# Two units of a modulation matrix moved from attention to routing, the first expert loads placed behind the first fetched rows, and gate products moved to GpSimd

## The chip, the cores and the metric

The kernel runs on one core of a Trainium2 chip. TensorE (PE) multiplies, VectorE (DVE) and ScalarE (ACT) work on tiles, GpSimd (POOL) does some elementwise work and issues the gathers and scatters, SyncE's queue (SP) issues the loads of all weights. The metric is the device time of one execution in microseconds; lower is better.

## What is computed

Two layers of a transformer block for 512 latent tokens and 256 context tokens, model width 1024, all in float32. Each layer has a modulation (a vector times a 1024 x 6144 matrix, for latents and context), a mixer of three kinds of attention, and a feed-forward part in which each of 16 experts chooses its tokens. The latter and the frame, cut to what matters here:

```python
def expert_choice_ffn(h, w_router, w_gate, w_up, w_down):
    cap = CAPACITY_FACTOR * n // N_EXPERTS
    aff = softmax(h @ w_router)
    g, idx = lax.top_k(aff.transpose(0, 2, 1), cap)
    xs = h[bidx, idx]
    hid = silu(xs @ w_gate) * (xs @ w_up)
    y = (hid @ w_down) * g[..., None]
    return zeros_like(h).at[bidx, idx].add(y)

for l in range(DEPTH):
    mod = silu(c) @ w_mod[l] + b_mod[l]      # split into sh_a, sc_a, gt_a, sh_f, sc_f, gt_f
    ...
    x = x + gt_a * rms_norm(mix @ w_out[l], g_post_a)
    h = modulate(rms_norm(x, g_pre_f), sh_f, sc_f)
    x = x + gt_f * rms_norm(expert_choice_ffn(h, ...), g_post_f)
```

Layer 0 does all of it for the context tokens as well; layer 1 only for the latents, and its result x is the output.

## The kernel before

All weights come as one stream of units of 128 x 4096 floats (2 MB). SP loads them in a fixed order: in front of the experts into a ring of four slots (`load`, line 427), where unit n waits until unit n-4 has been used (`used`). The order in layer 0 is: four modulation units, five of the input projection, `MOD_GLA[0]` (two modulation units), `MOD_ATT` (twelve), two of the output projection, `MOD_ROUTE` (four), and then six units per expert. The 24 modulation units, 12 per layer, are all multiplied during layer 0, in places where PE has something else to wait for.

The order of each engine is written out by hand, engine by engine. On PE, `mod_rows` (line 1615) multiplies one modulation unit with the two vectors, eight matmuls of 128 x 512 that add into a bank; `mod_cols` (line 1626) folds a finished group of units (`MOD_GROUPS`) to columns, after ScalarE has copied the bank (`modrow`, line 742), and DVE adds the bias (`mod_out`, line 1059).

**The first attention** (`attend`) is a software pipeline over pairs of heads, three pairs deep. The first twelve pairs are those of the context tokens (`CTX_PAIRS`). In step p PE does `mods(p)` (one unit of `MOD_ATT` while p < 12), turns the probabilities of pair p-2 (line 1837), multiplies the scores of pair p (line 1823), then the values of pair p-3 (line 1871) and a turn of the reciprocals (line 1874). DVE copies the turned probabilities (line 1237), scales an output (line 1265), and takes the maxima of the scores (line 1222) up to line 1226.

**The first routing** (`route`): PE multiplies the router (line 1989) and sums to logits (line 1994), then one modulation unit while DVE and ScalarE make the affinities, turns these (line 2001), writes the gates of this half into rows (line 1918), and multiplies three more modulation units. Meanwhile DVE finds the top tokens of each expert in eight rounds (lines 1447 to 1449) and hands back values and indices, which PE turns (lines 2010 and 2012). From them DVE makes lists of rows (`rows_l`, `rows_c`), and POOL fetches the first pair of experts' rows from memory (`fetch`, lines 581 and 583, counted by `xs_rows`). PE fills this time with ten products nobody reads, `keep_busy(10)` (line 1983), and then turns the rows (lines 2025 and 2030).

**The experts** (`ffn`): up products for latents (line 2089) and context (line 2097) on units 0 to 3 of an expert, down products (lines 2172 and 2179) on units 4 and 5. In the first expert the order is latents of unit 0, context of units 0 and 1, latents of units 1, 2 and 3. Six slots hold the units; in layer 0 SP issues the first expert's loads at line 464. Loads 0 and 1 go as soon as the last users of their ring slots are done, and `if l == 0 and j == 2` puts load 2, and all behind it, behind the first fetch.

**The end** (`post_last`, line 1398): for each of four tiles of 128 tokens DVE adds the last experts' part to the accumulator (`last_add`, line 1406, ACC in SBUF plus a bank of PSUM), takes a reciprocal (line 1412), multiplies with the reciprocal and the gate row `GROW_F[0]` into `GAIN_X` (line 1413), and adds that to X (line 1415). ScalarE takes the squares of each accumulated tile. SP stores each tile (line 497). POOL's last work before is `x_again`, four loads of X.

## Time and profile before

| what | before |
|---|---|
| median of 3 runs | 1984.68 us (1984.42 to 1984.73) |
| the profiled execution, its own time | 1987.76 us |
| its span | 1986.0 us |
| mean granted TensorE clock | 0.979 |
| PE busy | 1852.5 us, 93% of the span |
| PE weight loads | 878.1 us, 44% |
| DVE busy | 518.4 us, 26% |
| ACT busy | 457.9 us, 23% |
| POOL busy | 158.0 us, 8% |
| DMA, mean over the span | 272 GB/s, 540.82 MB |

The profile is one execution. Its span runs from the first to the last instruction; the execution's own time has a little around it, and the runs without a profile are a little shorter. Busy shares are averages over stages with different limits: in the experts of layer 1 the DMA engines move about 427 GB/s throughout, in those of layer 0 PE works without a gap, and in the attentions and routings the engines wait for one another by turns.

### The profile page before, as it was taken

Reading aid. Unit: us, or ns where it says so; the run is one execution under the profiler, and the core shown is the slowest. Engines: PE = TensorE matmul, PEld = TensorE weight load, DVE = VectorE, ACT = ScalarE, POOL = GpSimd, SP = SyncE. Lnnn points to the kernel's source line nnn. Section 1 sums busy time; section 2 is a strip of 40 time slices with the busy share of each in tenths; the row PEclk is TensorE's granted clock in tenths of the full one; section 3 lists DMA queues with packets and bytes.
Section 4 is the critical chain, followed back from the end, with each engine's and each line's share of the span. In section 5 each row is a group of like instructions: output and inputs, shape, how many; then the busy total and the mean of one; then the engine's idle time right before and its main releaser. Section 6 shows DMA issues by size and latency. Waiting matters only on the chain.

```text
span 1986.0 us, 28060 instructions
## 1 busy us (share of the span) xinstructions
PE 1852.5 (93%) x12106; PEld 878.1 (44%) x12106; DVE 518.4 (26%) x1178; ACT 457.9 (23%) x961; POOL 158.0 (8%) x225
## 2 busy tenths in 40 slices
PE   4999999999899999999999999989987998888886
PEld 2555555864333333333333555568642332233322
DVE  2020576742410000000002403467433110011113
ACT  4132123533311101110112404135331111111012
POOL 0000011110011111111111000021010000000000
PEclk8999999999899999999999999999998999999998
DMA  9311187012599999999999412130159999999996
GB/s 405 132 43 54 36 355 297 23 65 85 217 357 396 414 404 410 399 418 400 411 410 374 167 43 85 43 149 23 44 192 381 426 426 426 427 427 426 427 427 249
DMA packets 54028, 540.82 MB, mean 272 GB/s; under 512 B 6528, under 2 KB 8704, under 8 KB 22960
## 3 DMA queue, kind: packets, MB, share of 16 engines
q1 hardware_dynamic: 36704, 488.82, 59.2%
q0 software_dynamic: 17088, 50.67, 7.8%
q8 instruction: 69, 1.13, 0.2%
q14 instruction: 23, 0.19, 0.0%
q10 hardware_dynamic: 144, 0.01, 0.0%
HBM read 515.75 MB, written 23.72 MB: 272 GB/s over the span
## 4 chain that ended last, share of the span: by engine, by line
PE 81%; DMA 12%; DVE 5%; ACT 2%; issue 1%; SPq 0%; DVEq 0%; ACTq 0%
PE ps L2089 17%; PE ps L1691 10%; PE ps L2172 9%; PE ps L1924 7%; PE ps L1668 6%; PE ps L2097 6%; DMA ring<-in_wstream 5%; DMA work<-in_wstream 3%; DMA big<-in_wstream 3%; PE ps L1871 3%; PE ps L2179 3%; PE ps L2042 2%; PE ps L1844 1%; PE ps L1615 1%; PE ps L1660 1%; PE ps L1837 1%
## 5 line engine op out<-in xcount | busy, mean ns | idle before, releaser
L2089 PE MATMUL ps<-ring,work 128*32 128x512 f32 (+1 forms) x2560 | 342.6, 596 | 12.8 <-DMA ring<-in_wstream 10.2
L1528 DVE TENSOR_TENSOR work<-glao,ps 128x512 f32<-128x512 f32 x31 | 21.3, 687 | 772.8 <-ACT glao L940 399.5
L2089 PEld LDWEIGHTS ps<-ring,work 128*32 128x32 f32 (+1 forms) x2560 | 104.6, 116 | 242.7 <-issue 228.6
L1691 PE MATMUL ps<-hT,ring 128*128 128x512 f32 (+1 forms) x592 | 208.6, 511 | 3.5 <-issue 2.1
L2172 PE MATMUL ps<-big,work 128*32 128x512 f32 (+1 forms) x1216 | 163.5, 598 | 2.1 <-ACT work L900 2.1
L1691 PEld LDWEIGHTS ps<-hT,ring 128*128 128x128 f32 x592 | 112.9, 192 | 97.1 <-issue 87.1
L1924 PE MATMUL ps<-ring,hT 128*128 128x512 f32 x320 | 138.8, 592 | 0.0
L2097 PE MATMUL ps<-ring,work 128*32 128x512 f32 x1024 | 118.9, 594 | 0.0
L1668 PE MATMUL ps<-ring,hT 128*128 128x384 f32 (+3 forms) x384 | 110.9, 451 | 0.0
L2089 PE MATMUL ps<-big,work 128*64 128x512 f32 x384 | 86.6, 595 | 15.0 <-DMA big<-in_wstream 15.0
L1924 PEld LDWEIGHTS ps<-ring,hT 128*128 128x128 f32 x320 | 60.4, 191 | 72.2 <-issue 72.2
L755 ACT ACTIVATE work<-ps,work 128x512 f32<-128x512 f32 (+2 forms) x120 | 80.1, 669 | 50.6 <-DVE work L1228 24.2
L1668 PEld LDWEIGHTS ps<-ring,hT 128*128 128x128 f32 x384 | 70.5, 190 | 39.5 <-issue 15.3
L2172 PEld LDWEIGHTS ps<-big,work 128*32 128x32 f32 (+1 forms) x1216 | 44.4, 115 | 89.5 <-issue 83.1
L1222 DVE TENSOR_REDUCE work<-ps 128x2 f32<-128x1024 f32 (+2 forms) x60 | 70.9, 1181 | 17.3 <-PE ps L1820 16.3
L1871 PE MATMUL ps<-work,big 128*64 128x128 f32 x928 | 63.9, 279 | 5.4 <-DVE hT L1265 5.4
L949 ACT ACTIVATE glao<-ps 128x512 f32<-128x512 f32 x16 | 9.6, 597 | 239.1 <-PE ps L2089 239.1
L2097 PEld LDWEIGHTS ps<-ring,work 128*32 128x32 f32 x1024 | 32.1, 110 | 69.8 <-issue 69.8
L688 ACT ACTIVATE big<-ps 128x512 f32<-128x512 f32 (+1 forms) x41 | 20.8, 508 | 181.7 <-PE ps L1691 178.2
L940 ACT ACTIVATE glao<-ps 128x512 f32<-128x512 f32 x15 | 9.0, 597 | 230.7 <-PE ps L2089 230.7
L2089 PEld LDWEIGHTS ps<-big,work 128*64 128x64 f32 x384 | 27.0, 137 | 73.3 <-issue 54.4
L2179 PE MATMUL ps<-big,work 128*32 128x256 f32 x1024 | 58.2, 379 | 0.0
(330 smaller groups left out, 2177.3 us busy)
## 6 DMA issues: line engine op xcount, KB each, us to landing
ring<-in_wstream SPq DMA_DIRECT2D x150, 2048.0 KB, 16.8
big<-in_wstream SPq DMA_DIRECT2D x68, 2048.0 KB, 18.7
hT<-in_wstream SPq DMA_DIRECT2D x12, 1024.0 KB, 30.8
work<-in_wstream SPq DMA_DIRECT2D x12, 1024.0 KB, 33.4
x_kept<-big POOLq DMA_DIRECT2D x14, 512.0 KB, 3.5
big<-x_kept POOLq DMA_DIRECT2D x12, 512.0 KB, 5.5
work<-in_nat_bias POOLq DMA_DIRECT2D x32, 128.0 KB, 2.4
xn_lat<-big POOLq DMA_DIRECT2D x8, 512.0 KB, 3.8
```

Source lines behind the costliest of these rows:

```text
L755: S.activation(PR[2 * (q % 2) + j][:, 0:nl + CTX], head_scores(q, nl)[:, j, :], ACT.Exp, bias=st["neg"][:, j:j + 1], scale=SCALE, accum_ou ...
L1222: link(V.reduce_max(st["max"], head_scores(p, nl), AX))
L1528: V.tensor_tensor(HIDL, SGL, bank(1), ALU.mult).then_inc(sem("hid"), 1)
L1668: last = T.matmul(bank(n % 4, k_), hTv[:, kc, t * P:(t + 1) * P], v[:, kc, 0:k_], start=kc == 0, stop=kc == KC - 1)
L1691: last = T.matmul(bank(n % 4, tn), uw[:, j * D + kc * P:j * D + kc * P + P], hTv[:, kc, t0:t0 + tn], start=kc == 0, stop=kc == KC - 1)
L1871: T.matmul(PV[HD * i:HD * i + HD, :], values(kind, h + i, keys[i][j], local), PTP[q % 2][:, i, j * P:(j + 1) * P], start=j == 0, stop=j == ...
L1924: return T.matmul(bank(2 * (i % 2) + j), hTv[:, kc, t * P:(t + 1) * P], u[:, kc, :], start=kc == 0, stop=kc == KC - 1)
L2042: last = T.matmul(ob, PT_L[half][:, t * P:(t + 1) * P], YL[half], start=True, stop=True)
L2089: last = T.matmul(bank(m)[r:r + block, :], XST[:, kc, e, b:b + block], gate_up[j][kk][:, m * D + h * 512:m * D + (h + 1) * 512], start=kc ...
L2097: last = T.matmul(bank(2)[32 * g:32 * g + 32, :], XST[:, kc, e, CAP_L:CW], gate_up[j][kk][:, g * 512:(g + 1) * 512], start=kc == 0, stop=k ...
L2172: last = T.matmul(bank(6 if ctx_too else 3)[r:r + block, :], HT[:, kc, b:b + block], down[j][kc % 4 // 2][:, kc % 2, h * 512:(h + 1) * 512 ...
L2179: last = T.matmul(bank(4, D // 4)[32 * g:32 * g + 32, :], HT[:, kc, CAP_L:CW], down[j][kc % 4 // 2][:, kc % 2, g * (D // 4):(g + 1) * (D / ...
```

## The change

It has four parts. `MOD_ATT` loses its last two units, 16 and 17, to the front of `MOD_ROUTE`, which now has six; so the last two context pairs of the first attention have no `mod_rows`, the output projection's units come two places earlier in the stream, and in the first routing one unit stands behind the logits as before, three behind the gate rows, and two, with the fold, behind the turns of the picked values and indices. `keep_busy(10)` becomes `keep_busy(4)` there. SP waits for the first fetched rows in front of expert load 0 instead of load 2. At the end POOL multiplies each accumulated tile with the gate row into one of two buffers (`GAINED`), and DVE multiplies that with the reciprocal and adds X in one operation; for the last tile in two halves, each stored on its own.

```diff
@@ -39,9 +39,9 @@
 CTX_PAIRS = NCT * (NAT_H + SWA_H) // 2
 ATT_ENDS = [CTX_PAIRS // 2, CTX_PAIRS]
 MOD_GLA = [[4, 5], [22, 23]]
-MOD_ATT = list(range(6, 18))
-MOD_ROUTE = list(range(18, 22))
-MOD_GROUPS = [(0, 4), (4, 6), (6, 12), (12, 18), (18, 22), (22, 24)]
+MOD_ATT = list(range(6, 16))
+MOD_ROUTE = list(range(16, 22))
+MOD_GROUPS = [(0, 4), (4, 6), (6, 12), (12, 16), (16, 22), (22, 24)]
 
 IN_AT = [MOD_EARLY, 0]
 OUT_AT = [IN_AT[0] + IN_UNITS + len(MOD_GLA[0]) + len(MOD_ATT), 0]
@@ -243,6 +243,8 @@
         take(2 * D)
 
         SQUARES, GAIN_X = w(tokens_at, D), w(tokens_at + D, D)
+        GAINED = [GAIN_X, w(tokens_at + KC * 3 * CW, D)]
+        assert KC * 3 * CW >= 2 * D and tokens_at + KC * 3 * CW + D <= outputs_at
         GROW_F = [w(picked_at + D, D), w(picked_at, D)]
         RPART = w(outputs_at, TOK)
         COLS_L, PART, SROWS = v3(take(4 * PAIRS), 4), take(2), take(2 * NE)
@@ -453,7 +455,7 @@
             for l in range(DEPTH):
                 last = FFN_AT[l] - 1
                 for j in range(SLOTS):
-                    if l == 0 and j == 2:
+                    if l == 0 and j == 0:
                         sp.wait_ge(sem("xs_rows"), fetched(l, 1))
                     if j < RING:
                         s = (j + FFN_TURN[l]) % RING
@@ -494,8 +496,14 @@
                         load(n)
             for t in range(NLT):
                 sp.wait_ge(sem("x_ready"), t + 1 + (DEPTH - 1) * NLT)
-                sp.dma_start(out[t * P:(t + 1) * P, :], X[:, t, :]).then_inc(sem("stored"), 16)
-            sp.wait_ge(sem("stored"), 16 * NLT)
+                if t + 1 < NLT:
+                    sp.dma_start(out[t * P:(t + 1) * P, :], X[:, t, :]).then_inc(sem("stored"), 16)
+                else:
+                    for h in range(2):
+                        c = slice(h * D // 2, (h + 1) * D // 2)
+                        sp.wait_ge(sem("x_ready"), t + 1 + h + (DEPTH - 1) * NLT)
+                        sp.dma_start(out[t * P:(t + 1) * P, c], X[:, t, c]).then_inc(sem("stored"), 16)
+            sp.wait_ge(sem("stored"), 16 * (NLT + 1))
 
 
         @block.gpsimd
@@ -637,6 +645,11 @@
                     for i in range(1, PAIRS):
                         fetch_next(i)
                     x_again()
+                    for i, t in enumerate(tiles(l)):
+                        if i >= 2:
+                            pool.wait_ge(sem("x_ready"), i - 1 + l * NLT)
+                        pool.wait_ge(sem("acc"), LAST_ACC + i + 1)
+                        pool.tensor_tensor(GAINED[i % 2], ACC[:, t, :], GROW_F[0], ALU.mult).then_inc(sem("gained"), 1)
 
         @block.scalar
         def _(act):
@@ -1410,10 +1423,11 @@
                 for i, t in enumerate(ts):
                     dve.wait_ge(sem("psq"), i + 1 + before("psq", l, "f"))
                     link(V.reciprocal(rs[:, t:t + 1], ss[:, t:t + 1]))
-                    link(V.scalar_tensor_tensor(GAIN_X, ACC[:, t, :], rs[:, t:t + 1], GROW_F[0], ALU.mult, ALU.mult))
                     dve.wait_ge(sem(f"x_rows{t}"), X_AGAIN[l])
-                    V.tensor_tensor(X[:, t, :], X[:, t, :], GAIN_X, ALU.add).then_inc(sem("x_ready"), 1)
-                    dve.wait_ge(sem("x_ready"), t + 1 + l * NLT)
+                    dve.wait_ge(sem("gained"), i + 1)
+                    for a in range(0, D, D if i + 1 < len(ts) else D // 2):
+                        c = slice(a, a + (D if i + 1 < len(ts) else D // 2))
+                        V.scalar_tensor_tensor(X[:, t, c], GAINED[i % 2][:, c], rs[:, t:t + 1], X[:, t, c], ALU.mult, ALU.add).then_inc(sem("x_ready"), 1)
                     if i + 2 < len(ts):
                         last_add(i + 2)
 
@@ -1779,7 +1793,7 @@
                     if l == 0 and p == ATT_ENDS[1]:
                         pe.wait_ge(sem("mod_out"), 3)
                         mod_cols(3, MODROW, bank(5))
-                    if l == 0 and p < CTX_PAIRS:
+                    if l == 0 and p < len(MOD_ATT):
                         mod_rows(MOD_ATT[p], bank(2 if p < ATT_ENDS[0] else 5))
 
                 def operands(p):
@@ -2002,15 +2016,18 @@
                 last.then_inc(sem("affT"), 1)
                 gate_rows(l, "f")
                 if l < DEPTH - 1:
-                    for n in MOD_ROUTE[1:]:
+                    for n in MOD_ROUTE[1:4]:
                         mod_rows(n, bank(0))
-                    mod_cols(4, SGL, bank(1))
                     pe.wait_ge(sem("grow_out"), 1 + before("grow_out", l, "f"))
                 pe.wait_ge(sem("vals"), 1 + l * PER["vals"])
                 T.transpose(bank(4, m), VALW[0:m, :], ident[0:m, 0:m]).then_inc(sem("pickedT"), 1)
                 pe.wait_ge(sem("picked"), 1 + l * PER["picked"])
                 T.transpose(bank(5, m), IDXW[0:m, :], ident[0:m, 0:m]).then_inc(sem("pickedT"), 1)
-                keep_busy((10, 5)[l])
+                if l < DEPTH - 1:
+                    for n in MOD_ROUTE[4:]:
+                        mod_rows(n, bank(0))
+                    mod_cols(4, SGL, bank(1))
+                keep_busy((4, 5)[l])
 
             def ffn(l):
                 ctx_too = l < DEPTH - 1
```

PE at the last two context pairs of the first attention, up to the fold of group 3. Before (1615 is `mod_rows`, 1626 the fold):

```order
L1615 MATMUL ps<-ring,silu_c 32x512 x8
L1837 MATMUL ps<-cst,work 128x128 x4
L1823 MATMUL ps<-big 128x256 x2
L1871 MATMUL ps<-work,big 64x128 x4
L1874 MATMUL ps<-cst,work 128x128
L1615 MATMUL ps<-ring,silu_c 32x512 x8
L1837 MATMUL ps<-cst,work 128x128 x4
L1823 MATMUL ps<-big 128x256 x2
L1871 MATMUL ps<-work,big 64x128 x4
L1874 MATMUL ps<-cst,work 128x128
L1626 MATMUL ps<-cst,work 128x6x2 x4
```

and with the change (1629 and 1640 are their new lines):

```order
L1851 MATMUL ps<-cst,work 128x128 x4
L1837 MATMUL ps<-big 128x256 x2
L1885 MATMUL ps<-work,big 64x128 x4
L1888 MATMUL ps<-cst,work 128x128
L1851 MATMUL ps<-cst,work 128x128 x4
L1837 MATMUL ps<-big 128x256 x2
L1885 MATMUL ps<-work,big 64x128 x4
L1888 MATMUL ps<-cst,work 128x128
L1640 MATMUL ps<-cst,work 128x4x2 x4
```

Both pairs have lost their eight matmuls with the ring's unit, and the fold takes four columns of units where it took six.

SP's queue from the last modulation units of the attention to the first expert's six loads (427, now 429, is `load`; 464, now 466, the expert loads 0 to 5). Before:

```order
L427 DMA ring<-in_wstream 128x4096 [waits modrow] x14
L427 DMA ring<-in_wstream 128x4096 [waits wo] x2
L464 DMA ring<-in_wstream 128x4096 [waits modrow] x2
L464 DMA ring<-in_wstream 128x4096 [waits modrow,xs_rows]
L464 DMA ring<-in_wstream 128x4096 [waits modrow]
L464 DMA big<-in_wstream 128x4096 [waits x_saved]
L464 DMA big<-in_wstream 128x4096
```

and with the change:

```order
L429 DMA ring<-in_wstream 128x4096 [waits modrow] x12
L429 DMA ring<-in_wstream 128x4096 [waits wo] x2
L429 DMA ring<-in_wstream 128x4096 [waits modrow] x2
L466 DMA ring<-in_wstream 128x4096 [waits modrow,xs_rows]
L466 DMA ring<-in_wstream 128x4096 [waits modrow] x3
L466 DMA big<-in_wstream 128x4096 [waits x_saved]
L466 DMA big<-in_wstream 128x4096
```

The last two loads of line 429 are the modulation units that stood in the attention; the wait for `xs_rows` has moved from the third expert load to the first.

PE in the first routing, from the turn of the affinities to the turn of the first rows (2001, 2010, 2012, 1983, 2025 are now 2015, 2023, 2025, 1997, 2042). Before:

```order
L2001 MATMUL ps<-cst,work 80x128 x2
L1918 MATMUL ps<-cst,gcol 128x128 x16
L1615 MATMUL ps<-ring,silu_c 32x512 x24
L1626 MATMUL ps<-cst,glao 128x4x2 x4
L2010 MATMUL ps<-cst,work 128x80
L2012 MATMUL ps<-cst,work 128x80
L1983 MATMUL ps<-cst 128x512 x10
L2025 MATMUL ps<-cst,big 128x128 x8
L2030 MATMUL ps<-cst,big 128x64 x8
```

and with the change:

```order
L2015 MATMUL ps<-cst,work 80x128 x2
L1932 MATMUL ps<-cst,gcol 128x128 x16
L1629 MATMUL ps<-ring,silu_c 32x512 x24
L2023 MATMUL ps<-cst,work 128x80
L2025 MATMUL ps<-cst,work 128x80
L1629 MATMUL ps<-ring,silu_c 32x512 x16
L1640 MATMUL ps<-cst,glao 128x6x2 x4
L1997 MATMUL ps<-cst 128x512 x4
L2042 MATMUL ps<-cst,big 128x128 x8
```

Two units and the fold stand between the turns of the picks and the filler, where only ten filler products stood.

DVE at the end, tiles 0 and 1 from the first reciprocal. Before:

```order
L1412 RECIPROCAL small<-small 128x1 [waits psq]
L1413 SCALAR_TENSOR_TENSOR work<-hT,small,work 128x1024 [waits dve_chain]
L1415 TENSOR_TENSOR big<-big,work 128x1024 [waits x_rows0,dve_chain]
L1406 TENSOR_TENSOR hT<-hT,ps 128x1024 [waits comb,x_ready]
L1412 RECIPROCAL small<-small 128x1 [waits psq]
L1413 SCALAR_TENSOR_TENSOR work<-hT,small,work 128x1024 [waits dve_chain]
L1415 TENSOR_TENSOR big<-big,work 128x1024 [waits x_rows1,dve_chain]
L1406 TENSOR_TENSOR hT<-hT,ps 128x1024 [waits comb,x_ready]
```

and with the change:

```order
L1425 RECIPROCAL small<-small 128x1 [waits psq]
L1430 SCALAR_TENSOR_TENSOR big<-work,small,big 128x1024 [waits gained,x_rows0,dve_chain]
L1419 TENSOR_TENSOR hT<-hT,ps 128x1024 [waits comb]
L1425 RECIPROCAL small<-small 128x1 [waits psq]
L1430 SCALAR_TENSOR_TENSOR big<-work,small,big 128x1024 [waits gained,x_rows1,dve_chain]
L1419 TENSOR_TENSOR hT<-hT,ps 128x1024 [waits comb]
```

The gate product of line 1413 is gone, the combined operation waits for POOL's `gained`, and the next addition no longer waits for `x_ready`.

## Rows read from the trace of the kernel before

**Rows 1.** page, section 4: the chain that ended last, by engine
```profile
PE 81%; DMA 12%; DVE 5%; ACT 2%; issue 1%; SPq 0%; DVEq 0%; ACTq 0%
```

**Rows 2.** chain of waits, one context pair of the first attention: start, us, what
```profile
285.74 0.66 PE ps L1871 x8
286.66 1.85 PE ps L1615 x16
288.51 0.60 PE ps L1837 x4
290.41 0.66 PE ps L1871 x8
```

**Rows 3.** timeline of DVE, its first and last operation of that pair
```profile
289.14 0.69 DVE L1237 COPY work<-ps 128x512 f32<-128x512 f32 x1 [2.21 <-PE ps L1837]
291.44 0.16 DVE L1226 TENSOR_TENSOR work<-prm,work 128x2 f32<-128x2 f32 x1
```

**Rows 4.** chain of waits, first routing: one unit's products; the ten filler products
```profile
527.89 3.55 PE ps L1615 x16
544.70 10.51 PE ps L1983 x20
```

**Rows 5.** windows: stretch, us, busy (PE, PEld, DVE, ACT, POOL), PEclk, DMA share, GB/s
```profile
544.30:548.20 3.90, 3.90 (x6) 1.84 (x7) 3.34 (x27) 0.00 (x0) 1.02 (x1) 0.50 0.00 0
557.80:559.60 1.80, 0.00 (x0) 0.00 (x0) 1.77 (x8) 0.00 (x0) 1.05 (x2) 1.00 1.02 437
994.00:1027.00 33.00, 33.00 (x336) 11.67 (x332) 3.49 (x10) 6.13 (x14) 2.74 (x2) 1.00 1.02 416
```

**Rows 6.** timeline of SP's queue: the loads behind the first rows
```profile
553.03 0.81 SPq L464 DMA_DIRECT2D ring<-in_wstream  x2
553.88 1.16 SPq L464 DMA_DIRECT2D big<-in_wstream  x2
```

**Rows 7.** DMA, us to landing: loads issued at 553.03, 553.41, 553.88 and 554.36
```profile
ring<-in_wstream SPq DMA_DIRECT2D x1, 2048.0 KB, 7.7
...
ring<-in_wstream SPq DMA_DIRECT2D x1, 2048.0 KB, 14.2
big<-in_wstream SPq DMA_DIRECT2D x1, 2048.0 KB, 21.0
...
big<-in_wstream SPq DMA_DIRECT2D x1, 2048.0 KB, 25.4
```

**Rows 8.** chain of waits, PE in the first expert of layer 0
```profile
559.67 3.64 PE ps L2089 x32
566.75 10.34 PE ps L2089 x96
582.32 1.72 PE ps L2172 x16
593.37 3.43 PE ps L2089 x32
```

**Rows 9.** timeline of DVE, last stage: first addition; last gate product and sum
```profile
1966.83 1.22 DVE L1406 TENSOR_TENSOR hT<-hT,ps 128x1024 f32<-128x1024 f32 x1 [13.57 <-PE ps L2237]
1980.37 1.28 DVE L1413 SCALAR_TENSOR_TENSOR work<-hT,small,work 128x1024 f32<-128x1024 f32 x1
1981.69 1.23 DVE L1415 TENSOR_TENSOR big<-big,work 128x1024 f32<-128x1024 f32 x1
```

**Rows 10.** DMA issues at the end: the stores of the output
```profile
out_x<-big SPq DMA_DIRECT2D x4, 512.0 KB, 2.6
```

**Rows 11.** timeline of POOL: gate products in the two layers
```profile
275.28 3.44 POOL L552 TENSOR_TENSOR glao<-glao,big 128x1536 f32<-128x1536 f32 x1
...
1312.17 2.35 POOL L552 TENSOR_TENSOR glao<-glao,big 128x1024 f32<-128x1024 f32 x1
```

**Rows 12.** DVE's line 1228: an operation beside POOL's; all twenty, min/median/max ns
```profile
275.85 2.90 DVE L1228 TENSOR_SCALAR work<-work 128x2 f32<-128x2 f32 x1
...
L1228 DVE TENSOR_SCALAR work<-work x20: 168/169/2896, 272.9 to 1391.2; 128x2 f32<-128x2 f32 x20
```

## The prediction

> **What bounds the kernel now.** I read first the chain that ended last. It is TensorE (PE) for 81% and DMA for 12% [rows 1]; the DMA part lies in layer 1's experts, so a delay in front of those moves them as a whole. Then I followed the chain through the three stretches that the change touches.
>
> In the first attention the chain runs round a loop of PE and VectorE (DVE), once per pair of heads. From one pair's value products at 285.74 to the next at 290.41 are 4.67 us, and in them lie one unit's modulation products, 1.85 us, in series with the turn of the probabilities, 0.60 us [rows 2]. DVE's work of that pair goes from 289.14 to 291.60, 2.46 us [rows 3]. So a pair is held by PE's own list, not by DVE and not by a load.
>
> In the first routing PE ends with ten filler products, 10.51 us [rows 4], and then turns the first fetched rows. SP issues the expert loads 2 and 3 as soon as those rows are there, at 553.03 and 553.41, and loads 4 and 5 behind them [rows 6]. Loads 0 and 1 had been issued before and were there. In the experts of layer 0 PE is busy for 33.00 of 33.00 us [rows 5]: a delay at their start is not made up.
>
> At the end DVE alone works through four tiles: an addition of 1.22 us, a gate product of 1.28 us and a sum of 1.23 us each [rows 9], from 1966.83 to 1982.92.
>
> **The change, attention.** Pairs 10 and 11 lose their modulation products: 2 x 1.85 us. Without them a pair would take 4.67 - 1.85 = 2.82 us, still above DVE's 2.46, so nothing takes their place and I take the whole **-3.7 us**. Both ends: if DVE and the handovers held the pair at 3.3 us it would be -2.7; more than 3.7 nothing supports. The stream's order stays in the same four slots, so the two output units simply arrive two places earlier, and PE wants them only after the attention.
>
> **The change, routing, PE's side.** The unit after the logits and the three after the affinities are as many as before. Two units and the fold now stand behind the picked rows, and six filler products are gone. The clock was 0.50 in the 3.90 us from 544.30 [rows 5], and a unit at such a clock took 3.55 us [rows 4]. Two units at the low clock are 7.1 us, four fillers at the old mean 4 x 1.05 = 4.2 us: 11.3 against 10.5 us, or 9.6 if the second unit has the full clock (1.85). So PE is ready between 0.9 us earlier and, with the copy and fold, some 2 us later. I count nothing, for the cover is the next item: PE has to wait for weights anyway. If that cover were gone, this would cost up to 2 us. DVE waits for the fold before it goes on to its expert work, which PE's rows release only later; ScalarE likewise.
>
> **The change, routing, the loads.** Here is the price. The early slots that loads 0 and 1 had go to the last two modulation units, and now load 0 waits for the first rows, with five loads queued behind it on SP. The queue after 553.03 is in the trace already: its first four loads landed 7.7 us after 553.03, 14.2 after 553.41, 21.0 after 553.88 and 25.4 after 554.36 [rows 6, 7], that is at 560.7, 567.6, 574.9 and 579.8. They were loads 2 to 5. They become loads 0 to 3, with 4 and 5 behind them, 4.9 us apart like the last two: 584.7 and 589.6.
>
> PE wanted load 0 at 559.67, load 1 three quarters through the stretch up to 566.75 (565.0), loads 2 and 3 at 570.2 and 573.6 (the 10.34 us are three units), load 4 at 582.32 [rows 8]. Now load 0 holds it to 560.7 (+1.1), load 1 is wanted at 566.0 and there at 567.6 (+1.6), load 2 at 572.8 against 574.9 (+2.1), load 3 at 578.3 against 579.8 (+1.5). The third stands at 579.8 where it was 573.6: **+6.2 us**. Load 4 is wanted at 588.5 and there at 584.7, and from then on one unit is wanted every 5.6 us ((593.37 - 559.67) / 6) and lands every 4.9, so the delay ends there.
>
> Bounds: the wide steps of 6.9 and 7.3 us fall where the second rows are fetched. If all steps were 4.9, load 3 would be there at 575.4, and the cost would be 1.8 us. Upwards: if PE's clock fell in these waits for as long as it was low at 544.30, 3.9 us at half speed lose 2 us more: 8.2. A wait of 1.80 us at 557.80 left the clock at 1.00 [rows 5], and none of the new ones is much longer, so I keep 6.2, read directly.
>
> **The change, the end.** GpSimd (POOL) takes the gate product; for 128x1024 with two inputs its nearest row is 2.35 us [rows 11]. DVE keeps the addition and one combined operation, priced as the old gate product, 1.28 us. If the two engines ran side by side, POOL would be the longer: products 1968.1 to 1970.4 and to 1972.8, DVE's sum and third addition beside them, the third product done at 1975.4, the fourth at 1978.1, the halved last sum at 1979.5. That is -3.4 us.
>
> But the trace has a warning. A DVE operation on two values per partition took 2.90 us, where the median of twenty is 169 ns, and it ended at 278.75, with POOL's product that began at 275.28 and lasted 3.44 us [rows 11, 12]. DVE stood until POOL was done. That was an operation with one input in SBUF; the new sum has two there. No row has such a one beside a POOL product. I price it by the row there is: it stands too. Then it matters who starts first. If DVE always did, each tile would cost 2.35 + 1.28 = 3.63 us, 14.5 in all from 1968.1: about 1982.8, -0.1 us. If POOL always did: products to 1970.4 and 1972.8, sum 0 to 1974.1, addition to 1975.4, product to 1977.8, sum 1 to 1979.1, addition to 1980.3, product to 1982.7, sum 2 to 1984.0, sum 3 with its reciprocal to 1985.5: +2.6 us. POOL's second product needs nothing new, so it starts first once; the later ones are near ties. I take the middle, +1.3.
>
> The Trainium skill says this outright (page "SBUF — State Buffer", section "Who interferes with whom"): a DVE instruction with two SBUF inputs contends with a GpSimd instruction that reads SBUF, and the one that starts second stands for the whole of the other. By that rule the end would cost between -0.1 and +2.6 us, and without it gain 3.4; the trace agrees with the standing itself (2.90 against 0.169 us), for an operation with one input.
>
> The last store is half a tile. A tile of 512 KB took 2.6 us [rows 10]; half of it less at 416 GB/s [rows 5] is -0.6 us. Ends: 0 and -1.3.
>
> **Sum**, in the profiled execution (span 1986.0, 1987.76 with what lies around it): -3.7 + 6.2 + 1.3 - 0.6 = +3.2 us, a span of 1989.2. The runs' median, 1984.7, is 3.1 us below the profiled time; a difference carries over: **1987.9 us**.
>
> **Rivals.**
> (a) POOL always first, or the clock falling in PE's waits: +4.5 to +6.5 us, 1989.2 to 1991.2. For it: near ties in which POOL has nothing else to do. Against: short waits, and the 1.80 us that left the clock alone.
> (b) DVE's sums don't stand, loads as forecast: -3.7 + 6.2 - 3.4 - 0.6 = -1.5 us, 1983.2. For it: no row shows two inputs standing. Against: one input did.
> (c) The loads come 4.9 us apart, and the sums stand: -3.7 + 1.8 + 0.7 = -1.2 us, 1983.5. Against: the same queue at the same time had steps of 6.9 and 7.3.
> (d) The other sign: loads 4.9 apart and engines side by side at the end: -3.7 + 1.8 - 4.0 = -5.9 us, 1978.8. It needs load 3 there by 575.4; every us later takes one off, and from 577.3 on it is no gain that can be told.
> That the change doesn't do what it says is no rival: the order on each engine shows all three parts.
>
> **Chances.** A measurement of this kernel can tell about 0.2%, 4 us. The forecast with the middle or the better order at the end (+1.8 to +3.2): 0.30, within. (a) 0.30, slower. (b) 0.15 and (c) 0.08, within. (d) 0.17, faster. So faster 0.17, within 0.53, slower 0.30. The range leaves out the low end of (d) and what lies above +6.3: 1980.0 to 1991.0.
>
> **What would show it.** In the profile after: the first attention's end some 3.7 us earlier; SP's six loads in a row just behind the first rows; PE waiting for a DMA in front of its units 0 to 3, 6 us in all, in a kernel that had no such wait there; PE ready for unit 0 before it lands. At the end: DVE's combined operation lasting 2 to 3.6 us instead of 1.3 where a POOL product runs, each ending with it. I am wrong on the loads if units 1 to 3 start without a wait, wrong on the end if the combined operations all take 1.3 us, wrong on PE's side if unit 0 has landed long before PE asks.

## The result, and the profile after

The changed kernel takes 1992.31 us (median of 5 runs, 1989.14 to 1994.28) and the kernel before 1984.68 us (median of 5, 1983.03 to 1987.49). The ratio is 1.0034, 95% interval 1.0023 to 1.0045: slower by 6.7 us, 4.6 to 8.9 (the two medians lie 7.6 apart). The forecast was 3.2 us slower, 1987.9 us, with a range of 1980.0 to 1991.0: the measured time lies above all of it. The profiled execution of the changed kernel is the one of 1992.31 us, with a span of 1990.3 us against 1986.0.

Before the stretches are compared, one thing must be set apart. The first attention begins 2.3 us earlier in the after profile (its first unit's products at 265.98, before at 268.24). The change doesn't touch that part. In the other profiles of this study, most of which leave it alone too, the point lies between 264.8 and 268.4. So all that follows counts from that point on. From there to the span's end it is 1717.8 us before and 1724.3 after: +6.6 us, which is what the runs show.

**Attention.** The chain of waits after, over three of its last pairs: start, us, engine, tile and line.

```profile
307.61 0.66 PE ps L1885 x8
...
310.27 0.66 PE ps L1885 x8
...
312.93 0.66 PE ps L1885 x8
```

A pair without modulation products takes 2.66 us, where one with them takes 4.67 [rows 2]. The products' 1.85 us are gone from the chain, and the turn of the probabilities takes 0.45 us of it for 0.60. From the first unit's products to the router's, the stretch is 4.1 us shorter (248.4 us, before 252.5).

**First expert.** The timeline of PE after: start, us, then in brackets the idle time ahead and what ended it.

```profile
549.30 1.04 PE L2042 MATMUL ps<-cst,big 128*128 128x128 f32 x8
...
554.76 3.64 PE L2106 MATMUL ps<-ring,work 128*32 128x512 f32 x32 [2.73 <-DMA ring<-in_wstream]
...
561.50 1.92 PE L2114 MATMUL ps<-ring,work 128*32 128x512 f32 x16 [1.39 <-DMA ring<-in_wstream]
...
568.67 3.64 PE L2106 MATMUL ps<-ring,work 128*32 128x512 f32 x32 [1.80 <-DMA ring<-in_wstream]
573.57 3.64 PE L2106 MATMUL ps<-ring,work 128*32 128x512 f32 x32 [1.26 <-DMA ring<-in_wstream]
```

Each of the first four units of weights is waited for. The timeline of SP's queue shows why; the six loads stand in a row behind the fetched rows, where two of them had been issued at 531.50 and 535.45 before:

```profile
546.89 1.96 SPq L466 DMA_DIRECT2D ring<-in_wstream  x4
548.89 1.03 SPq L466 DMA_DIRECT2D big<-in_wstream  x2
```

Ahead of them the DMA engines had little to do: their share was 0.45 from 540.0 to 545.5 and 0.10 from there to 547.0.

**The end.** The timelines of DVE and POOL after, then that of SP:

```profile
1967.85 1.22 DVE L1419 TENSOR_TENSOR hT<-hT,ps 128x1024 f32<-128x1024 f32 x1 [13.60 <-PE ps L2254]
...
1971.64 3.25 DVE L1430 SCALAR_TENSOR_TENSOR big<-work,small,big 128x1024 f32<-128x1024 f32 x1 [0.88 <-POOL work L652]
1974.81 1.21 DVE L1419 TENSOR_TENSOR hT<-hT,ps 128x1024 f32<-128x1024 f32 x1
...
1976.13 3.46 DVE L1430 SCALAR_TENSOR_TENSOR big<-work,small,big 128x1024 f32<-128x1024 f32 x1
...
1980.83 3.46 DVE L1430 SCALAR_TENSOR_TENSOR big<-work,small,big 128x1024 f32<-128x1024 f32 x1
...
1984.40 1.41 DVE L1430 SCALAR_TENSOR_TENSOR big<-work,small,big 128x512 f32<-128x512 f32 x2
```
```profile
1969.15 4.66 POOL L652 TENSOR_TENSOR work<-hT,work 128x1024 f32<-128x1024 f32 x2 [7.43 <-DVE hT L1419]
1976.16 2.35 POOL L652 TENSOR_TENSOR work<-hT,work 128x1024 f32<-128x1024 f32 x1 [2.35 <-DVE hT L1419]
1980.86 2.34 POOL L652 TENSOR_TENSOR work<-hT,work 128x1024 f32<-128x1024 f32 x1 [2.35 <-DVE hT L1419]
```
```profile
1985.23 0.94 SPq L505 DMA_DIRECT2D out_x<-big  x2
```

DVE's combined sum takes 3.25 to 3.46 us beside a POOL product and ends 1.1 us behind it, every time (1978.51 and 1979.59, 1983.20 and 1984.29). A tile takes 4.70 us, before 3.91. The last store is issued at about 1985.8 and its 256 KB land 2.5 us later, at 1988.3; the span ends at 1990.3, 2.0 us after that. Before, the last store of 512 KB landed 0.5 us ahead of the end.

### The profile page after: what moved, and what is told of

It is laid out like the page before. It is cut to its first block, busy times and chain, and to the rows that moved or that the text cites. A ratio compares the mean times of both kernels' runs of the same rounds, so it can differ in the third digit from the quotient of the medians.

```text
span 1990.3 us, 28037 instructions
## 1 busy us (share of the span) xinstructions
PE 1846.1 (93%) x12094; PEld 873.3 (44%) x12094; DVE 519.4 (26%) x1175; ACT 458.0 (23%) x961; POOL 167.4 (8%) x229
## 4 chain that ended last, share of the span: by engine, by line
PE 75%; DMA 15%; DVE 5%; issue 2%; ACT 2%; SPq 0%; POOL 0%; DVEq 0%; POOLq 0%; ACTq 0%
PE ps L2106 15%; PE ps L1705 10%; PE ps L2189 9%; PE ps L1938 7%; DMA ring<-in_wstream 6%; PE ps L1682 6%; PE ps L2114 5%; DMA work<-in_wstream 3%; DMA big<-in_wstream 3%; PE ps L1885 3%; PE ps L2196 2%; PE ps L2059 2%; DMA acc_ctx<-work,add_c 2%; PE ps L1858 1%; PE ps L1674 1%
## 5 line engine op out<-in xcount | busy, mean ns | idle before, releaser
L768 ACT ACTIVATE work<-ps,work 128x512 f32<-128x512 f32 (+2 forms) x120 | 80.1, 669 | 47.0 <-DVE work L1241 23.9
L1235 DVE TENSOR_REDUCE work<-ps 128x2 f32<-128x1024 f32 (+2 forms) x60 | 70.8, 1181 | 17.1 <-PE ps L1834 16.1
## 6 DMA issues: line engine op xcount, KB each, us to landing
work<-in_wstream SPq DMA_DIRECT2D x12, 1024.0 KB, 33.4
```

Source lines behind the costliest of these rows:

```text
L768: S.activation(PR[2 * (q % 2) + j][:, 0:nl + CTX], head_scores(q, nl)[:, j, :], ACT.Exp, bias=st["neg"][:, j:j + 1], scale=SCALE, accum_ou ...
L1235: link(V.reduce_max(st["max"], head_scores(p, nl), AX))
```

## The experiments

All kernels below were profiled once and timed in five rounds. Since one profile shows single microseconds and the runs only to some 2 us either way, each is given by both: the ratio with its interval, and six stretches of its profile, in us. They are: from the attention's first unit to the router's products; from there to the turn of the first fetched rows; from there to unit 0 of the first expert; from there to the second addition of layer 0's closing on DVE; from there to the first addition of the last stage; and from there to the span's end.

| kernel | attention | to rows' turn | to unit 0 | to closing | layer 1 | end | sum | ratio (interval) |
|---|---|---|---|---|---|---|---|---|
| before | 252.5 | 34.2 | 4.6 | 536.7 | 870.5 | 19.2 | 1717.8 | 1 |
| after | 248.4 | 34.9 | 5.5 | 543.2 | 869.9 | 22.5 | 1724.3 | 1.0034 (1.0023-1.0045) |
| e_end | 252.6 | 33.8 | 4.6 | 536.7 | 870.4 | 22.5 | 1720.6 | 1.0019 (1.0010-1.0028) |
| e_end_whole | 252.6 | 33.4 | 4.6 | 536.7 | 870.1 | 22.5 | 1719.8 | 1.0019 (1.0010-1.0028) |
| e_split_only | 252.6 | 32.8 | 4.6 | 536.7 | 871.2 | 18.8 | 1716.6 | 1.0001 (0.9992-1.0010) |
| e_end_memset | 252.6 | 34.1 | 4.6 | 536.6 | 870.5 | 16.1 | 1714.5 | 0.9986 (0.9977-0.9995) |
| e_end_last_dve | 252.6 | 34.0 | 4.6 | 536.7 | 870.3 | 20.1 | 1718.3 | 1.0003 (0.9994-1.0012) |
| e_pool_last | 252.6 | 34.2 | 4.6 | 536.7 | 870.5 | 23.4 | 1722.0 | 1.0022 (1.0013-1.0031) |
| e_mods | 248.4 | 34.9 | 5.4 | 543.7 | 872.7 | 19.1 | 1724.2 | 1.0031 (1.0020-1.0042) |
| e_wait_only | 252.6 | 33.3 | 6.0 | 544.5 | 870.5 | 19.1 | 1726.0 | 1.0029 (1.0018-1.0040) |
| e_mods_wait2 | 248.3 | 37.5 | 4.7 | 538.3 | 869.3 | 19.2 | 1717.2 | 0.9996 (0.9988-1.0005) |
| e_one_wait2 | 250.6 | 36.8 | 4.6 | 536.7 | 870.2 | 19.1 | 1718.0 | 0.9997 (0.9987-1.0007) |
| e_mods_wait1 | 248.6 | 34.3 | 4.6 | 540.7 | 868.3 | 19.2 | 1715.7 | 0.9999 (0.9990-1.0008) |
| e_mods_wait1_fill2 | 248.4 | 33.2 | 4.6 | 541.4 | 869.7 | 19.1 | 1716.4 | 0.9997 (0.9988-1.0006) |
| e_before_wait1 | 252.6 | 34.3 | 4.6 | 539.9 | 869.7 | 19.1 | 1720.3 | 1.0007 (0.9998-1.0016) |
| e_mods_wait1_hold | 248.0 | 35.3 | 4.6 | 538.1 | 872.9 | 19.1 | 1718.1 | 0.9993 (0.9984-1.0002) |
| e_wait_only_hold | 252.6 | 33.7 | 7.3 | 540.7 | 872.8 | 19.2 | 1726.3 | 1.0033 (1.0023-1.0042) |
| e_before_fill8 | 252.6 | 32.5 | 4.6 | 537.1 | 868.5 | 19.1 | 1714.4 | 0.9978 (0.9967-0.9989) |
| e_fill8_again | 252.6 | 32.8 | 4.6 | 536.9 | 868.5 | 19.1 | 1714.5 | 0.9991 (0.9982-1.0000) |
| e_fill8_split | 252.5 | 32.9 | 4.6 | 537.3 | 867.9 | 18.7 | 1713.9 | 0.9981 (0.9972-0.9990) |

How far may a row be trusted? The attention's column is the same to 0.1 us in every kernel that doesn't touch it, and so is the closing's in the seven kernels with ten fillers and an unmoved wait (before, e_end, e_end_whole, e_split_only, e_end_memset, e_end_last_dve, e_pool_last), which are one program up to the end. In these seven the column to the rows' turn varies by 1.4 us (32.8 to 34.2), and layer 1 by 1.1 us (870.1 to 871.2). Both go with the clock that TensorE was granted: e_split_only, the shortest in the one and the longest in the other, had 0.85 to the rows' turn, where before had 0.80, and 0.98 in the 80 us from 1113 on, where before had 1.00.

**The end.** e_end is the kernel before with the last part of the change's diff alone. e_end_whole is that with the last tile's sum and store in one piece, as before; e_split_only has the halves without GpSimd's products (the store's edit is that of the change):

```
-                    V.tensor_tensor(X[:, t, :], X[:, t, :], GAIN_X, ALU.add).then_inc(sem("x_ready"), 1)
+                    for a in range(0, D, D if i + 1 < len(ts) else D // 2):
+                        c = slice(a, a + (D if i + 1 < len(ts) else D // 2))
+                        V.tensor_tensor(X[:, t, c], X[:, t, c], GAIN_X[:, c], ALU.add).then_inc(sem("x_ready"), 1)
```

> The kernel before with the end of the change alone (GpSimd's products, the combined sums, the last store in halves). Theory: each of VectorE's combined sums stands until GpSimd's product of a later tile is over, 3.3 us for 1.3 us, and the half-tile stores give nothing: first last_add to the last store's landing 22.4 us against 19.1, the kernel +3.3 us, ratio 1.0017. Rival: the end costs what was forecast, +0.7 us, and the rest of the loss lies in the start of layer 0's experts or its closing: ratio 1.0004.

> The same end, but the last tile's sum and store in one piece, as before. Theory: the 4.70 us period of a tile stays and makes +1.9 us from the first last_add to the last sum; the last store ends 3.05 us after its issue begins, so +1.9 to +2.4 us in all. Against the whole end of the change the difference tells what the halves are worth: 1.0 to 1.4 us slower by halves if the after profile's tail of 4.46 us behind the first half's issue is the rule, 0.6 us faster by halves if it was one bad landing.

> The kernel before, with VectorE's last sum and the last store in halves and nothing else. Forecast: -0.6 us. Rival, by the after profile: a half store lands no sooner (2.4 us against 2.6) and two instead of one make the tail longer, 0 to +1.0 us. Either way the ratio lies within 0.0006 of 1, so the verdict rests on the profile's tail.

The end alone costs 3.3 us in its stretch. The whole pieces cost the same, 22.5 us, so the halves are neither to blame nor of use beside GpSimd's products; on their own they save 0.4 us (19.2 to 18.8), which the runs can't tell (1.0001). The expectation of e_end_whole, +1.9 to +2.4 us, was wrong in its second half: without the split the tail stayed long.

e_end_memset takes away what POOL reads (the gate and the tile are left out of the last sum):

```
-                        pool.tensor_tensor(GAINED[i % 2], ACC[:, t, :], GROW_F[0], ALU.mult).then_inc(sem("gained"), 1)
+                        pool.memset(GAINED[i % 2], 1.0).then_inc(sem("gained"), 1)
```

> The end in whole pieces, but GpSimd fills its buffer with ones instead of multiplying two tiles (the gate and the tile are left out of the last sum). If VectorE's sum stands because GpSimd streams two tiles out of the same memory, the sum takes 1.3 us again and the end is 1.5 us or more shorter than before. If it stands for any instruction of GpSimd, or for the hand-over by semaphore, the sum stays above 3 us or waits as long ahead of itself.

The timelines of POOL and of DVE in e_end_memset:

```profile
1967.63 0.95 POOL L646 MEMSET work<- 128x1024 f32 x1 [0.67 <-DVE hT L1413]
```
```profile
1967.68 1.29 DVE L1422 SCALAR_TENSOR_TENSOR big<-work,small,big 128x1024 f32<-128x1024 f32 x1
```

The same DVE instruction beside a POOL instruction that only writes takes 1.29 us and ends at 1968.97; had it stood and ended 1.1 us behind POOL's, as beside the products, that would be 1969.7. So DVE stands beside a POOL product that reads two tiles, and not beside one that only writes. Counted from the first addition, DVE's last sum ends after 10.8 us, where it takes 18.0 in the changed kernel: 7.1 us less. But the span ends only 6.4 us earlier, 5.2 us behind that sum.

That tail was the surprise. The waits of SP at the program's end (line 148 is where the block ends), of before, after, e_end_memset and e_pool_last: us in total, times, longest:

```profile
SPq L148 <- PEq L148: 0.2, 1, 0.2
```
```profile
SPq L148 <- PEq L148: 1.8, 1, 1.8
```

```profile
SPq L148 <- PEq L148: 2.4, 1, 2.4
```
```profile
SPq L148 <- PEq L148: 4.4, 1, 4.4
```

At the block's end SP waits for another engine, however early its own store has landed. The rows name PE's sequencer, but PE's last product was over 11 us or more before the end in all four; they don't say which engine it was. GpSimd's times do: in the four kernels with late GpSimd work the span ends 7.1 to 7.2 us behind GpSimd's last instruction: 1983.20 and 1990.3 after, 1979.74 and 1986.9 in e_end, 1977.58 and 1984.7 in e_end_whole, 1973.69 and 1980.8 in e_end_memset. Before, GpSimd's last instruction issues a DMA at about 1960. Two runs test this:

```
                     x_again()
+                    pool.wait_ge(sem("x_ready"), NLT + l * NLT)
+                    pool.memset(GAIN_X[:, 0:1], 0.0)
```

and in e_end_last_dve, whose end is otherwise that of e_end_whole:

```
-                    for i, t in enumerate(tiles(l)):
+                    for i, t in enumerate(tiles(l)[:-1]):
...
+                    else:
+                        dve.wait_ge(sem("x_ready"), i - 1 + l * NLT)
+                        link(V.scalar_tensor_tensor(GAINED[i % 2], ACC[:, t, :], rs[:, t:t + 1], GROW_F[0], ALU.mult, ALU.mult))
+                        V.tensor_tensor(X[:, t, :], X[:, t, :], GAINED[i % 2], ALU.add).then_inc(sem("x_ready"), 1)
```

> The kernel before with one GpSimd memset of 128x1 that waits for the last tile's sum, work that nobody waits for. In the four kernels with GpSimd products the span ends 7.11, 7.12, 7.16 and 7.1 us behind GpSimd's last instruction, whatever the stores do. Theory: that is a fixed time between a late GpSimd instruction and the end of the program, so the span ends 7.1 us behind the memset, 4 us later than before: ratio 1.002. Rival: the memset ends with the sums, before the last store has landed, and costs nothing: ratio 1.0000.

> The end of the change in whole pieces, but the last tile's product and sum on VectorE as before, so GpSimd's last instruction comes one tile earlier. Theory: the 4.7 us period of the tiles before stays, the tail behind the last store is 2.7 us again instead of 4.28: from the first last_add to the span's end 21 to 22 us (22.5 with four products, 19.17 before), ratio 1.001.

The timeline of POOL in e_pool_last, whose span is 1988.3:

```profile
1981.03 0.10 POOL L641 MEMSET work<- 128x1 f32 x1 [22.25 <-DVE big L1417]
```

One memset of 0.10 us on which nothing depends makes the kernel 4.4 us slower (1.0022; 4.2 us in its stretch), and the span ends 7.2 us behind it. With the last tile on DVE, GpSimd's last product ends at 1973.63, the 7.1 us are over before the store has landed, and the end is 20.1 us, of the 22.5 with four products. That is under the 21 to 22 expected, because the third sum then has no product beside it (1.29 us): 0.8 us come from there and 1.6 from the tail, which is before's again (3.1 us behind DVE's last sum). So of the changed kernel's 3.3 us at the end, 1.9 are the slower tiles and 1.4 the tail. What the 7.1 us consist of no row shows.

**The modulation units and the loads.** e_mods is the change without its end. e_wait_only is the kernel before with one edit:

```
-                    if l == 0 and j == 2:
+                    if l == 0 and j == 0:
                         sp.wait_ge(sem("xs_rows"), fetched(l, 1))
```

> The change without its end: two modulation units moved, the wait ahead of load 0, the old end. Theory: -3.7 us in attention, 0 in the routing, +6.2 us in the first expert: +2.5 us, ratio 1.0013; if the later closing of layer 0 (+1.5 us in the changed kernel's profile) belongs to the change, +4.0 us.

> The kernel before with the wait for the first rows ahead of load 0 and nothing else. Theory: the first expert loses the whole 6.2 us, ratio 1.0031, with waits before units 0 to 3 as in the changed kernel. Rival: part of the loss came from the moved products, then under 4 us.

e_wait_only loses 1.4 us ahead of unit 0 and 7.8 us behind it, 8.2 us over all stretches; its runs say 5.8 us (3.6 to 7.9), so they can't tell it from the 6.2 forecast. No product is moved in it: the place of SP's wait alone makes a loss as large as that of e_mods (6.2 us by its runs, 4.0 to 8.3, and 6.4 by its stretches; +2.5, or +4.0 with a late closing, had been expected, and 2.2 of the 6.4 lie in layer 1). Up to unit 3 it is much as forecast: 1.4 us ahead of unit 0 and 5.3 behind, in the changed kernel 0.8 and 5.1. In e_wait_only PE's clock did fall in the wait:

```profile
556.71 5.34 PE L2089 MATMUL ps<-ring,work 128*32 128x512 f32 x32 [3.26 <-DMA ring<-in_wstream]
```

Unit 0 took 5.34 us for 3.64, at a granted clock of 0.68. That cost next to nothing, since PE only waited less for the units behind: from unit 0 to unit 3 it took 19.1 us, and 18.8 in the changed kernel, whose clock held. The rest of the loss comes 500 us later, in the closing of layer 0: 2.5 us in e_wait_only, 1.4 in the changed kernel. DVE's first addition there, in the timelines of before and of after:

```profile
1085.53 2.35 DVE L1348 TENSOR_TENSOR big<-big,ps 128x1024 f32<-128x1024 f32 x2 [4.12 <-PE ps L2052]
```
```profile
1088.04 2.35 DVE L1361 TENSOR_TENSOR big<-big,ps 128x1024 f32<-128x1024 f32 x2 [6.45 <-DMA big<-acc_ctx]
```

Before, DVE waited for PE there; now it waits for the accumulator of the context tokens to be read back from memory (acc_ctx). The transfers tell why. The DMA issues at 627.2 and 1026.7, the same load of the weights in two experts, and the first read of acc_ctx in the closing, of before and then of after (the last number is us to landing):

```profile
big<-in_wstream SPq DMA_DIRECT2D x1, 2048.0 KB, 18.4
...
big<-in_wstream SPq DMA_DIRECT2D x1, 2048.0 KB, 13.9
...
big<-acc_ctx POOLq DMA_DIRECT2D x1, 512.0 KB, 4.6
```
```profile
big<-in_wstream SPq DMA_DIRECT2D x1, 2048.0 KB, 21.8
...
big<-in_wstream SPq DMA_DIRECT2D x1, 2048.0 KB, 17.5
...
big<-acc_ctx POOLq DMA_DIRECT2D x1, 512.0 KB, 8.2
```

A load takes 3.4 us longer in an early expert and 3.6 us longer in the last. PE waits for none of them, so nothing of this shows in its rows, but the backlog of the first expert is never worked off: from 600 to 1060 the DMA share is 1.02 in both kernels. The reads of acc_ctx stand at its end, and DVE's first closing addition comes 2.3 us late, of which 0.9 is won back.

Then, in e_mods, the wait was put at load 2 and at load 1 (`j == 2`, `j == 1` in the line above), the latter also with `keep_busy((2, 5)[l])`; and one unit was moved instead of two, with the wait at load 2 and `keep_busy((7, 5)[l])`:

```
-MOD_ATT = list(range(6, 16))
-MOD_ROUTE = list(range(16, 22))
-MOD_GROUPS = [(0, 4), (4, 6), (6, 12), (12, 16), (16, 22), (22, 24)]
+MOD_ATT = list(range(6, 17))
+MOD_ROUTE = list(range(17, 22))
+MOD_GROUPS = [(0, 4), (4, 6), (6, 12), (12, 17), (17, 22), (22, 24)]
```

> The same, but SP waits for the first rows ahead of load 2, as before, so loads 0 and 1 go out once their slots' units (18 and 19) are multiplied, near 531 and 533 us, and move 4 MB before or beside the first rows. Theory (the wait's place costs the 6.2 us): PE no longer waits at units 0 to 3, -3.7 us, at most 1 us lost again on rows that share the engines with load 1. Rival (why the wait would have been moved): the rows come late by what is left of the two loads, and the picks' transposes or the gather turns wait 2 us or more: -1.5 us or worse.

> One unit moved instead of two (unit 16 stays in attention), its product behind the picks in the place of three fillers, the wait ahead of load 2, the old end. By the same sums: -1.85 us in attention, nothing in the routing, nothing in the first expert: ratio 0.9991. If loads 0 and 1, issued 1.8 us later than before, make the rows late, 0 to -1 us.

> Both units moved, the old end, SP's wait for the first rows ahead of load 1: load 0 alone goes out ahead of the rows, near 531 us, and has landed before they are asked for near 541 us. Theory: rows on time, gather turn 11.1 us behind the picks' turn as in the changed kernel, PE waits at no unit for more than 1 us in all, 536.7 us from unit 0 to layer 0's second closing sums as in before: -4 us, ratio 0.998. Rival: one load ahead is not enough, units 2 to 4 still come late by 1 to 2 us each and layer 0's closing stays late: 0 or slower.

> The same with two filler products instead of four behind the moved units. The rows land some 2.4 us before PE turns to them in the changed kernel, so fewer fillers should begin the gather turn 1.8 us earlier: ratio 0.997. Rival: TensorE's granted clock falls in the shorter row of work, and the first units of the expert run at half of it, as they do in some of the profiles here (5.3 us for 32 products, not 3.64): no gain or a loss of 1 to 2 us.

None is faster than before beyond its interval. With both loads ahead, the rows came late, as the rival said: the loads were issued at 532.23 and 533.95, the rows asked for at 542.03 were there at 552.9 (10.9 us, where 5.9 us were enough before), and PE turned them 3.2 us later than before. Besides, unit 0 ran at a granted clock of 0.67 and took 5.30 us for 3.64. With one load ahead the rows are on time, but PE waits 2.19 us for unit 3, and the closing is late again: 4.0 us lost behind unit 0, all that the attention had gained. There too the rival came true, and not the 0.998 expected. Two fillers less bring the turn 1.1 us earlier, but PE waits 2.60 us for the same unit, which then runs at a low clock (5.34 us for 3.64), so the 0.997 expected was missed as well. In e_one_wait2 the seven fillers took 8.99 us at a clock of 0.69 and lasted beyond the rows, so that run doesn't say what one unit alone is worth.

Why does every place of the wait lose? A modulation unit is also a load of 2 MB. In e_mods_wait2 the last two such loads are issued at 526.16 and 530.51, into the slots that the attention left; before, loads 0 and 1 went out at 531.50 and 535.45, some 20 us behind the last modulation loads (511.02). The move takes 4 MB out of the attention, where PE waits for none of its units and the DMA share falls to 0.22 and less from 320 to 500, and puts them just ahead of the expert loads, where the share is 0.99 from 532 to 542 in e_mods_wait2. That this is why each place loses is argued from these rows; no run moves the products without their loads.

The last runs test that backlog. Two (e_mods_wait1 and e_wait_only with the first edit below) hold back layer 1's first ring loads until acc_ctx has been read, one puts before's wait at `j == 1` and so moves a single load behind the rows, and one leaves all transfers alone and takes two fillers away:

```
                         n = IN_AT[1] + i
+                        if i == 0:
+                            for c in range(NCT):
+                                sp.wait_ge(sem(f"x_rows{NLT + c}"), ACC_READ_CTX)
```
```
-                keep_busy((10, 5)[l])
+                keep_busy((8, 5)[l])
```

> Both units moved, the wait ahead of load 1, the old end, and layer 1's first two ring loads held back until acc_ctx has been read back. Theory (backlog of 3.6 us on the DMA engines): the reads of acc_ctx land 3.6 us or more earlier than with the loads ahead of them, VectorE's first closing sum waits for PE alone (23.9 us behind the last scatter-add of acc_ctx, as before, where it was 26.4), and the kernel is 1.5 us faster than without the hold: ratio 0.9990 or under. Rival: the reads are late by themselves, or the held loads come late for layer 1's first projections: no gain.

> The wait ahead of load 0 alone, and the same hold. Theory: the closing's 2.5 us come back, the 6.7 us of the first expert stay: ratio 1.0020 where it was 1.0029. Rival: 1.0029 again.

> The kernel before with the wait ahead of load 1. No product moves. Theory: one load of 4.9 us moves from the idle DMA time ahead of the rows to behind them: waits of PE of 1 to 3 us in the first expert and a closing 1.6 us late, +2.5 to +4.5 us, ratio 1.0018, about half of what the wait ahead of load 0 costs. Rival: the first expert has slack for one load: under +1 us.

> The kernel before with 8 filler products instead of 10 behind the picks. The rows land 2 us before PE turns to them, so the gather turn starts 1 us earlier. If the loads bound the stage already, PE waits that long at a later unit or in the closing and nothing is gained (ratio 1.0000); if PE bounds it, -1.0 us (0.9995). The interval of the runs cannot tell these, the profile's milestones can.

With the hold the first read of acc_ctx takes 3.7 us in place of 8.5, and the closing's first addition stands 23.9 us behind the last scatter-add, as before (26.4 without the hold). The loads that are queued at the closing were the cause there. It brings nothing that the runs can tell (0.9993 and 1.0033, where 0.9990 or under and 1.0020 were expected): the held loads now run into the reads of acc_lat (up to 18.9 us, 12.0 without the hold), and the turn of the new rows begins 2.9 us later behind DVE's second addition (1.8 us in e_wait_only_hold). e_before_wait1 loses 3.2 us behind unit 0 by one load, of e_wait_only's 7.8; its runs say 1.4 us (1.0007, 0.9998 to 1.0016), less than the 2.5 to 4.5 expected and not clear of zero.

e_before_fill8 was expected to gain 1.0 us at most. It starts the rows' turn earlier (32.5 to 32.9 us in the three kernels with eight fillers, 32.8 to 34.2 in the seven with ten) and loses 0.4 us in the closing. It gains a second time: the 64 turns of the new rows in the closing take 7.40 us at clock 1.00, before 9.01 us at 0.81. The windows of before, then of e_before_fill8: stretch, us, busy (PE, PEld, DVE, ACT, POOL), clock, DMA share, GB/s.

```profile
1107.85:1116.86 9.01, 9.01 (x64) 8.82 (x64) 6.39 (x14) 4.13 (x10) 0.82 (x2) 0.81 0.94 372
```
```profile
1106.70:1114.10 7.40, 7.38 (x64) 7.19 (x64) 6.19 (x14) 4.02 (x10) 0.82 (x2) 1.00 1.00 402
```

It was run again, and once with the halves of the last store:

> The kernel before with 8 fillers behind the picks, run a second time. By the profile's milestones (gather turn 1.5 us earlier, layer 0's closing 0.4 us longer) the gain is 1.1 us, ratio 0.9994. If the first result repeats (0.9978), something beyond the milestones is faster. It is the version of these runs that may beat both kernels.

> The same with VectorE's last sum and the last store in halves, without any GpSimd product: 0.4 us less between the first last_add and the span's end (18.75 us, as with the halves alone, against 19.17), ratio 0.0002 under the kernel without the halves.

The profiles repeat, 1714.4 and 1714.5 us against 1717.8. Without the last stretch, which differs by design, the three kernels with eight fillers take 1695.2 to 1695.4 us and the seven with ten 1697.3 to 1698.6, so the gain is 1.9 to 3.4 us. The ratios, 0.9978 and 0.9991, lie on both sides of the 3.3 us (0.9983), so the first was partly luck. The full clock in the closing came in all three profiles with 8 fillers and in one other kernel's (e_mods_wait2), in none of the seven with ten fillers and an unmoved wait; why it is granted there is open. e_fill8_split, at 0.9981 (2.0 to 5.6 us faster than before), is the fastest by its stretches and beats both kernels.

## Why the prediction was wrong, step by step

- **Attention, -3.7 us:** right; 4.1 us. The pair without products takes 2.66 us where 2.82 was taken. One reading behind it was off: a pair is not held by PE's own list alone. 1.2 us of each pair's chain are DVE's, and PE stood idle 0.67 us ahead of its value products, before and after. The products came off in full because they stood in series with DVE's work.
- **Routing, PE's side, 0:** nearly. The four kernels with this order on PE, four fillers and rows that come in time (after, e_mods, e_mods_wait1, e_mods_wait1_hold) turn the rows 34.3 to 35.3 us behind the router's products, and the seven with the old order 32.8 to 34.2: about 1 us late, within the 2 us allowed for. The cover held in the changed kernel: unit 0 was waited for.
- **The loads, +6.2 us:** right in mechanism, place and nearly in size for the first expert: counted from the router's products, unit 3 starts 6.5 us later than before. It was wrong in its last sentence, "the delay ends there". It ended for PE. On the DMA engines 3.6 us of it stayed to the end of layer 0 and cost another 1.4 us there. The prediction read one unit wanted every 5.6 us and one landing every 4.9 and took the difference for slack. The row against it was there: a DMA share of 1.02 in the middle of the experts [rows 5] leaves no slack. The fetched rows and the scatter-adds use the same engines, and their share is in no term of that sum.
- **The end, +1.3 us:** the standing of DVE was right, the middle between the two orders was not. POOL's products won each near tie: the recorded starts are 1976.13 for DVE and 1976.16 for POOL, and DVE still ended 1.1 us after it. (Of the two orders the first was also summed wrong: 14.5 us from 1968.1 end at 1982.6, which is -0.3 us and not -0.1; the middle hardly moves.) That is +1.9 us (for whole tiles POOL always first had been put at +2.6; e_end_whole has +1.8). The rule of the Trainium skill (page "SBUF — State Buffer", section "Who interferes with whom"), that a DVE instruction with two SBUF inputs contends with a GpSimd instruction that reads SBUF and not with one that only writes it, stands the test here: 3.25 to 3.46 us beside a product with two inputs from SBUF, 1.29 us beside a memset.
- **The last store, -0.6 us:** this step failed outright, by 2.0 us. A half tile takes 2.4 to 2.5 us to land here and a whole one 2.6 [rows 10]; where the halves are the only change a half lands in 2.0 to 2.1 us and 0.4 us are saved (e_split_only), so the price itself was not far off. But the tail was not the store's at all: the program ends 7.1 us behind GpSimd's last instruction, which the change had moved from about 1960 to 1983. No term of the sum asked what ends the program apart from the store.

The stretches add up: -4.1 + 0.6 + 0.8 + 6.5 - 0.6 + 3.3 = +6.5 us from the attention on (6.6 before rounding), where +3.2 was forecast. 1.4 us of the difference lie in the closing and 2.6 at the end (0.6 in the tiles, 2.0 in the last store and the tail); the other terms give back 0.7 (attention 0.4 and layer 1, where nothing was changed, 0.6, against 0.3 in the loads). So the forecast missed by what it had left out, a delay that stays on the DMA engines and an end that waits for GpSimd. Rival (a), POOL first and +4.5 to +6.5 us, came nearest in size, for half its reason, and that part of it is luck: the clock didn't fall in the changed kernel's waits, and where it did, in e_wait_only, it cost next to nothing.

What is not settled: e_mods and e_end cost 6.2 and 3.8 us by their runs, 9.9 together, and the whole change 6.7; the stretches put them at 6.4 and 2.8. The intervals allow both to be right, and layer 1 alone differs by 2.8 us between the profiles of e_mods and after; 1.4 us of that are the turns of the new rows, 10.29 us at a clock of 0.70 in e_mods and 8.87 us at 0.82 after.

## What to carry to other kernels

A piece of work that is moved takes its loads along. Price them in the stage that they come to, and read that stage's DMA share before you call the difference of two rates slack: a late load that PE no longer waits for can still reach the next stage's first reads, hundreds of microseconds later. And ask of the last instruction on every engine when it ends, not only of the one that stores the output.

## What the runs showed of the hardware

The program ends 7.1 to 7.2 us behind a late GpSimd instruction, whether that is a product of 2.35 us or a memset of 0.10 us (five kernels), while DVE's last instruction may end 3.1 us before the end (before: 1982.92 and 1986.0). A DVE operation with two inputs from SBUF that starts within 0.03 us of a GpSimd product stands for all of it, even where its own start is recorded as the first (3.46 us for 1.28). And the clock granted in one stretch of 7 to 9 us was 1.00 in three profiles with two filler products less 550 us ahead of it, and 0.81 in seven without; why is open.
